# Own rows' output projection in three passes of rounded parts, on eight cores

## The chip, the cores and the metric

The kernel is one program on all 8 cores of one Trainium2 chip (trn2), two dies of four cores. Its time is the device time of the slowest core, in microseconds (us). The engines are named PE (TensorE), DVE (VectorE), ACT (ScalarE), POOL (GpSimd) and SP (SyncE, which issues most DMAs). Each engine works through its own list of instructions in order, and semaphores tie the lists together.

## What is computed

One step of a hybrid encoder: RMSNorm, one input projection to q, k, v, a forget gate and a gate path z for two groups of heads, forgetting attention and stick-breaking attention, then the part that matters here:

```python
def merge(oa, za, ob, zb, gn_a, gn_b, w_out):
    ya = rmsnorm(oa.reshape(b, t, WIDTH_A), gn_a) * jax.nn.silu(za)
    yb = rmsnorm(ob.reshape(b, t, WIDTH_B), gn_b) * jax.nn.silu(zb)
    return jnp.einsum("bte,ed->btd", jnp.concatenate([ya, yb], axis=-1), w_out)
...
        xp = xp + merge(oa, za, ob, zb, out_norm_a[l], out_norm_b[l], w_out[l])
...
    y_prompt = rmsnorm(xp, final_norm_g)
```

`w_out` is 1024 x 1024 in float32. There are 1024 prompt rows and, for each of 8 running streams, 16 new rows with a cache of 2048 earlier ones.

## The kernel before

Each core keeps 128 of the prompt rows as its own (every eighth) and one running stream with its 16 new rows. It projects k and v of all prompt rows, but q and z only of its own and its new rows.

The work of PE is laid out as a list `FILLS` of 76 products, each of which fills one PSUM bank: v by row tiles, k by column blocks, q, and at the end eight z blocks, `("z", 0)` to `("z", 7)`, which are fills 68 to 75 (z0 to z7 below). The function `schedule` (from line 160) hangs further steps behind the fills by number. Every engine runs the same list, fill by fill, and does its own part of each step (`run`, line 477), so a step's number sets its place in the order of every engine at once.

Weights come in 20 chunks of 256 columns (`CHUNKS`), four of them of the output projection (o0 to o3, in the rooms C2, C3, R0a and R0b); `LOAD_AT` says behind which fill SP asks for a chunk. k and v are computed from rounded parts: a high part, float32 rounded to the type F32R, and the rest, the low part; three products (high by high, high by low, low by high) take the place of one float32 product. ACT makes the high parts by a copy, DVE the low ones by a subtraction. q, z and the output projection are float32 products (lines 661, 868 and 891).

Around the change the order is this. Behind z1 to z7, DVE scales a z block out of PSUM (`z_new`, line 1197), ACT takes its sigmoid (line 984), and DVE multiplies both (`szT`, line 1203). `z_new` and `z_sig` have one buffer each, and the z fills alternate between two banks, so z(n+2) waits for DVE's `z_new` of z(n). Between them lie the last head pair's steps: four `turn` steps behind z2 to z5 (PE transposes at line 751, ACT copies the first half at 1037, DVE the second half at 1339 and masks it at 1344) and `values` behind z6 (PE line 776). Behind z6 stands `own_turn(0)` as well: PE transposes the normed rows of the first group (line 851) and DVE multiplies them by the gate into `y_T` (line 1426).

Behind z7, the last fill, `schedule` lists: `s_gate(1)` (DVE, gated new rows, line 1467), `own_norm(1)`, `own_out(0, 0)`, `s_out(0)`, `own_out(0, 1)`, `own_turn(1)`, `s_out(1)`, `s_sum`, `s_end`, `own_out(1, 0)`, `own_out(1, 1)`, `own_end`. `own_out(g, half)` is the own rows' output projection (line 868) for group g of the heads and two of the four o chunks: 8 float32 products of 128 x 256, each of them two records of PE. `s_out` is the same projection of the 16 new rows (line 891), which needs `s_gate(1)`; `s_sum` adds its parts (line 899). After the last product DVE adds the residual rows (line 1434), the final norm's root is taken, and the rows are stored.

Of the kernel before, what the change touches and what calls it, by code (L numbers as in the profile page):

```python
# [24 lines left out]
P = 128  # L25
# [15 lines left out]
NCOL = 256  # L41
# [108 lines left out]
STREAM_AT = [(44, 46, 47), (58, 62, 63)]  # L150

LOAD_AT = {3: 8, 4: 8, 5: 14, 6: 15, 7: 16, 8: 21, 9: 32, 10: 44, 11: 53, 12: 59, 13: 59, 14: 65, 15: 65, 16: 65, 17: 65, 18: 67, 19: 67}
SPLIT_AT = {3: 11, 5: 18, 6: 27, 9: 38, 10: 49, 11: 56}


def schedule():

    after = [[] for _ in FILLS]

    def put(n, *step):  # L160
        after[n].append(step)
# [24 lines left out]
    for p, (scores, turns, values) in enumerate(PAIR_AT):
        for n in range(4):
            put(turns + n, "turn", p, n // 2, n % 2)
    for p, (scores, turns, values) in enumerate(PAIR_AT):
        put(scores, "scores", p)  # L190
        for hh in range(2):
            put(WEIGH_AT.get((p, hh), scores), "weigh", p, hh)
        put(values, "values", p)
        put(values + 1, "keep", p)

    for n, (scores, turn, values) in enumerate(STREAM_AT):
        put(scores, "d_scores", n)
        if n:
            put(scores + 1, "d_scan")
        put(turn, "d_turn", n)  # L200
        for c in range(CH):
            put(values + c // 2, "d_values", n, c)
        put(values + 1, "d_new", n)
        put(values + 2, "d_keep", n)
        put(values + 3, "s_squares", n)
        put(values + 4, "s_norm", n)
    put(16, "store", 0)
    put(AT["v", 2, NT - 1], "store", 1)
    put(PAIR_AT[3][2] + 1, "own_norm", 0)
    put(AT["k", NB - 1, 2] + 1, "clear_ys")  # L210
    put(PAIR_AT[NB - 1][1] + 4, "own_turn", 0)
    put(AT["z", NB // 2 - 1] + 1, "s_gate", 0)
    for c, n in SPLIT_AT.items():
        put(n, "split", c)
    for step in (("s_gate", 1), ("own_norm", 1), ("own_out", 0, 0), ("s_out", 0), ("own_out", 0, 1), ("own_turn", 1), ("s_out", 1),
                 ("s_sum", 0), ("s_sum", 1), ("s_end",), ("own_out", 1, 0), ("own_out", 1, 1), ("own_end",)):
        put(len(FILLS) - 1, *step)
    return after
# [6 lines left out]
def build(nc, io):  # L225
# [3 lines left out]
    def sem(name):  # L229
        return sems.enter_context(nc.semaphore(name))  # L230
# [4 lines left out]
    with sems, ExitStack() as keep:  # L235
# [57 lines left out]
        def region(size):  # L293
            top[0] += size
            return top[0] - size
# [19 lines left out]
        for name, at in (("C0", AT_KB), ("C1", AT_KB + CHUNK), ("C2", AT_KB + 2 * CHUNK), ("C3", AT_KB + 3 * CHUNK),  # L315
                         ("R1a", AT_R1), ("R1b", AT_R1 + CHUNK), ("R0a", AT_R0), ("R0b", AT_R0 + CHUNK)):
            w_raw[name] = place(at, f"w_{name}", [P, KD, NCOL], F32)
        AT_HO = region(4 * KD * MINE)
        h_own = place(AT_HO, "h_own", [P, KD, MINE], F32)
        junk = place(AT_HO, "junk", [P, W], F32)  # L320
# [14 lines left out]
        v_nat = place(AT_V, "v_nat", [P, 2, NT, NCOL], F32)  # L335
        cT = place(AT_V + 4 * NT * NCOL, "cT", [H, KEYS], F32)
        y_T = place(AT_V, "y_T", [P, NB, P], F32)
        PW = KEYS // 2
        AT_PR = region(8 * PW)
        pr = place(AT_PR, "pr", [P, 2, PW], F32)  # L340
# [67 lines left out]
            sem("dv_done"), sem("dn_done"), sem("od_moved"), sem("dotr_ready"), sem("ots_moved"))  # L408
        z_sig_done, z_done = sem("z_sig_done"), sem("z_done")
        oss_done, oms_done, ors_done, on_done = sem("oss_done"), sem("oms_done"), sem("ors_done"), sem("on_done")  # L410
        ont_ready, yt_done = sem("ont_ready"), sem("yt_done")
        ssq_done, sss_ready, sms_step, srs_done = sem("ssq_done"), sem("sss_ready"), sem("sms_step"), sem("srs_done")
        yst_step, ys_zero, new_out, part_moved = sem("yst_step"), sem("ys_zero"), sem("new_out"), sem("part_moved")
        res_loaded = sem("res_loaded")
# [209 lines left out]
        def _(pe):  # L624
# [233 lines left out]
            def own_out(g, half):  # L858

                pe.wait_ge(yt_done, g + 1)  # L860
                if g == 0:
                    wait_moved(pe, len(FILLS) - 2 + half)
                    pe.wait_ge(sc_free, H)
                for c, _ in chunks_at(half):
                    i = w_place(O_CHUNK[c])
                    pe.wait_ge(w_loaded[i], 16 * w_turn(O_CHUNK[c]))
                    for k in range(4 * g, 4 * g + 4):
                        mm = pe.matmul(bank[:, out_bank(c), 0:NCOL], y_T[:, k, :], w_raw[i][:, k, :], start=(k == 0),  # L868
                                       stop=(k == NB - 1), skip_group_check=True)
                    if g:  # L870
                        mm.then_inc(out_ready, 1)

# [42 lines left out]
        def _(act):  # L915
# [172 lines left out]
            def own_end():  # L1088
                act.wait_ge(y_done, 3)
                act.dma_start(io["y_own"][:, W:], y_own[:, W:]).then_inc(stored, 16)  # L1090

            def s_squares(g):
                act.wait_ge(ots_moved, g + 1)
                if g:
                    act.wait_ge(sss_ready, g)
                act.activation(sq_s[:], oT_s[:, 4 * g:4 * g + 4, :], ACT.Square).then_inc(ssq_done, 1)
# [22 lines left out]
            for i in range(1, NX):  # L1119
# [5 lines left out]
                       "mine_squares": mine_squares, "split": split,  # L1125
                       "gates": gates, "gate_sums": gate_sums, "weigh": weigh, "turn": turn,
                       "values": values, "d_scores": d_scores, "d_turn": d_turn, "own_norm": own_norm,
                       "own_out": own_out, "s_squares": s_squares, "s_out": s_out, "s_sum": s_sum, "own_end": own_end})

# [1 line left out]
        def _(dve):  # L1133
# [284 lines left out]
            def own_turn(g):  # L1418
                dve.wait_ge(ont_ready, g + 1)
                dve.wait_ge(z_done, 4 * g + 4)  # L1420
                if g == 0:

                    dve.wait_ge(pv_done, 2 * QUADS - 2)
                    dve.wait_ge(k_stored, 64)
                y = y_T[:, 4 * g:4 * g + 4, :]
                dve.tensor_tensor(y, bank[:, PT, :].rearrange("p (j s) -> p j s", j=4), szT[:, 4 * g:4 * g + 4, 0:OWN], ALU.mult
                                  ).then_inc(yt_done, 1)

            def own_out(g, half):
                if g:  # L1430
# [58 lines left out]
            for i in range(1, NX):  # L1489
# [4 lines left out]
                       "mine_scale": mine_scale, "split": split,  # L1494
                       "past_sums": past_sums, "gates": gates, "gate_logs": gate_logs, "gate_parts": gate_parts, "gate_sums": gate_sums,
                       "weigh": weigh, "turn": turn, "keep": keep_o, "d_scores": d_scores, "d_scan": d_scan, "d_turn": d_turn, "d_new": d_new, "d_keep": d_keep, "own_norm": own_norm,
                       "own_turn": own_turn, "own_out": own_out, "own_end": own_end, "s_norm": s_norm, "s_gate": s_gate,
                       "s_sum": s_sum, "s_end": s_end})


# [197 lines left out]
```

## Time and profile before

| | us |
|---|---|
| median of 3 runs (lowest, highest) | 346.58 (346.37, 346.72) |
| the profiled execution's own time | 346.18 |
| its span, core 3, the slowest | 344.4 |
| the other cores' spans | 341.6 to 343.4 |
| busy: PE, DVE, ACT | 333.7, 157.7, 119.1 |
| chain that ended last: share of PE | 79% |

The span is from the first to the last instruction of the core; the profiled execution took 1.8 us more than that. Times in rows count from the span's start. Busy time of PE is not a measure of work alone, as its products overlap. "Idle before" in brackets is the time that an engine stood still ahead of an instruction, and the name behind the arrow is what ended it.

### The profile page before, as it was taken

How to read it: one execution, taken by the hardware profiler on the slowest of the kernel's cores; microseconds unless marked ns; L12 is line 12 of the kernel's file. 1: busy time of each engine (PE TensorE's matmuls, PEld its weight loads, DVE VectorE, ACT ScalarE, POOL GpSimd, SP SyncE). 2: the span in 40 equal slices, each digit the busy share in tenths (PEclk: the TensorE clock that was granted, in tenths of full speed). 3: DMA queues.
4: the chain of work that ended last, by engine and by line, in shares of the span. 5: the costliest groups of instructions: out<-in, count | busy, mean ns of one | idle time of the engine just before them, and what ended most of it. 6: DMA issues, size and time to landing. Idle time of an engine off the chain costs nothing.

```text
span 344.4 us, 6520 instructions; the slowest of 8 cores (341.6 to 344.4 us)
## 1 busy us (share of the span) xinstructions
PE 333.7 (97%) x2792; PEld 299.1 (87%) x2792; DVE 157.7 (46%) x291; ACT 119.1 (35%) x220; POOL 28.8 (8%) x53
## 2 busy tenths in 40 slices
PE   8999999999989999999999999999999999999993
PEld 8899898998887997998896889989969978999762
DVE  0684845548730523314413338419417463764144
ACT  1685883243311610220200354423205251611121
POOL 8100444000000000000000000120000000300000
PEclk9999999999999999999999999999999999999998
DMA  5979862494210025305003588750007957990002
GB/s 153 291 238 295 293 227 78 167 273 156 78 46 2 2 75 171 122 10 236 3 0 124 176 313 266 256 152 2 0 2 209 309 216 230 295 352 6 2 0 69
DMA packets 17390, 50.73 MB, mean 147 GB/s; under 512 B 3705, under 2 KB 11001, under 8 KB 13258
## 3 DMA queue, kind: packets, MB, share of 16 engines
q1 hardware_dynamic: 17218, 50.06, 44.6%
q8 instruction: 22, 0.36, 0.4%
q10 hardware_dynamic: 144, 0.26, 0.2%
q14 instruction: 6, 0.05, 0.0%
HBM read 48.54 MB, written 1.77 MB: 146 GB/s over the span
## 4 chain that ended last, share of the span: by engine, by line
PE 79%; DMA 6%; SPq 5%; issue 3%; ACT 2%; DVE 2%; POOL 1%; POOLq 0%; DVEq 0%; ACTq 0%
PE bank L686 24%; PE bank L677 20%; PE bank L661 10%; DMA x_nat<-in_x_nat 6%; PE bank L729 4%; PE bank L751 3%; PE bank L776 3%; PE bank L829 2%; PE bank L800 2%; PE bank L868 2%; SPq L520 2%; PE bank L667 2%; SPq L558 2%; PE bank L722 1%; PE bank L891 1%
## 5 line engine op out<-in xcount | busy, mean ns | idle before, releaser
L677 PE MATMUL bank<-w_hiR,hT_hi 128*128 128x256 f32 (+1 forms) x256 | 74.5, 291 | 1.7 <-DVE v_new L1223 0.9
L677 PE MATMUL bank<-w_hiR,hT_lo 128*128 128x256 f32 (+1 forms) x256 | 72.1, 281 | 0.0
L677 PE MATMUL bank<-w_loR,hT_hi 128*128 128x256 f32 (+1 forms) x256 | 72.0, 281 | 0.0
L677 PEld LDWEIGHTS bank<-w_hiR,hT_hi 128*128 128x128 f32 x256 | 48.3, 189 | 4.5 <-issue 3.2
L686 PE MATMUL bank<-hT_hi,w_hiR 128*128 128x346 f32 (+1 forms) x144 | 48.3, 335 | 0.2 <-ACT v_nat L976 0.2
L677 PEld LDWEIGHTS bank<-w_loR,hT_hi 128*128 128x128 f32 x256 | 48.2, 188 | 0.0
L677 PEld LDWEIGHTS bank<-w_hiR,hT_lo 128*128 128x128 f32 x256 | 48.2, 188 | 0.0
L686 PE MATMUL bank<-hT_hi,w_loR 128*128 128x346 f32 (+1 forms) x144 | 46.4, 322 | 0.0
L686 PE MATMUL bank<-hT_lo,w_hiR 128*128 128x346 f32 (+1 forms) x144 | 46.2, 321 | 0.0
L1240 DVE TENSOR_TENSOR kT<-bank,scale_all 128x346 f32<-128x346 f32 (+1 forms) x24 | 12.2, 513 | 47.9 <-PE bank L686 46.3
L976 ACT ACTIVATE v_nat<-bank,x_rs 128x256 f32<-128x256 f32 x32 | 15.3, 477 | 49.5 <-PE bank L677 49.5
L686 PEld LDWEIGHTS bank<-hT_hi,w_hiR 128*128 128x128 f32 x144 | 27.1, 188 | 2.6 <-issue 2.1
L686 PEld LDWEIGHTS bank<-hT_hi,w_loR 128*128 128x128 f32 x144 | 27.1, 188 | 0.5 <-issue 0.5
L686 PEld LDWEIGHTS bank<-hT_lo,w_hiR 128*128 128x128 f32 x144 | 27.1, 188 | 0.0
L661 PE MATMUL bank<-h_own,w_C 128*128 128x144 f32 x192 | 25.6, 289 | 0.0
L661 PEld LDWEIGHTS bank<-h_own,w_C 128*128 128x128 f32 x192 | 24.1, 190 | 1.7 <-issue 1.5
L1322 DVE TENSOR_TENSOR_SCAN om<-om,ahead 128x1024 f32<-128x1024 f32 x8 | 18.3, 2288 | 14.8 <-ACT om L1023 14.8
L1037 ACT ACTIVATE pT<-bank 128x512 f32<-128x512 f32 x16 | 9.6, 598 | 37.8 <-PE bank L751 37.8
L1141 DVE SCALAR_TENSOR_TENSOR hT_lo<-x_raw,g_col,hT_hi 128x256 fp32r<-128x256 f32 x32 | 13.2, 484 | 12.2 <-ACT hT_hi L929 12.2
L1312 DVE TENSOR_REDUCE rowmax<-bank 128x1 f32<-128x1024 f32 x8 | 9.8, 1220 | 19.6 <-PE bank L729 19.6
L1172 DVE TENSOR_TENSOR w_loR<-w_rawR,w_hiR 128x2048 fp32r<-128x2048 f32 x6 | 13.7, 2287 | 9.2 <-ACT w_hiR L957 9.2
L1015 ACT ACTIVATE pr<-bank,negmax 128x1024 f32<-128x1024 f32 x8 | 8.9, 1117 | 24.4 <-DVE negmax L1315 24.0
(222 smaller groups left out, 541.1 us busy)
## 6 DMA issues: line engine op xcount, KB each, us to landing
w_C<-in_w_cat SPq DMA_DIRECT2D x8, 1024.0 KB, 8.8
k_buf<-in_cache_k SPq DMA_DIRECT2D x8, 1024.0 KB, 7.2
v_buf<-in_cache_v SPq DMA_DIRECT2D x8, 1024.0 KB, 11.5
w_rawR<-in_w_cat SPq DMA_DIRECT2D x6, 1024.0 KB, 7.0
x_raw<-in_x_all SPq DMA_DIRECT2D x4, 1024.0 KB, 12.3
x_nat<-in_x_nat SPq DMA_DIRECT2D x8, 512.0 KB, 9.7
w_rawR<-in_w_cat SPq DMA_DIRECT2D x2, 528.0 KB, 10.2
w_rawC<-in_w_cat SPq DMA_DIRECT2D x1, 1024.0 KB, 6.0
```

The costliest lines, as they stand in the source:

```text
L661: mm = pe.matmul(bank[:, b, 0:MINE], w_raw[i][:, k, cols], h_own[:, k, :], start=(k == 0), stop=(k == KD - 1), skip_group_check=True)
L677: mm = pe.matmul(bank[:, b, 0:wide], h[:, k, t * P:t * P + P], w[:, k, 0:wide], start=(k == 0 and m == 0), stop=(k == KD - 1 and m == 2))
L686: mm = pe.matmul(bank[:, b, 0:end - first], w[:, k, cols], h[:, k, first:end], start=(k == 0 and m == 0), stop=(k == KD - 1 and m == 2))
L729: mm = pe.matmul(bank[:, SC + 2 * hh + half, :], qT[rows, p, :], kT[rows, slot, 512 * half:512 * half + 512], start=bool(sb_), stop=True, ...
L751: mm = pe.transpose(bank[:, PT, (j % 4) * wide:(j % 4) * wide + wide], pr[first:P, hh, j * P:j * P + P], ident[first:P, first:P])
L776: mm = pe.matmul(bank[HD * hh:HD * hh + HD, PV, seen:P], v_nat[:, v_slot(p), t, head_cols(p, hh)], pT[:, 1024 * hh + t * P + seen:1024 * h ...
L976: act.activation(v_nat[:, q % 2, t, :], bank[:, b, 0:NCOL], ACT.Copy, scale=scale).then_inc(moved_act, 1)
L1141: dve.scalar_tensor_tensor(out=hT_lo[:, k, xcols(i)], in0=x, scalar=g_col[:, k:k + 1], in1=hT_hi[:, k, xcols(i)].bitcast(F32), op0=ALU.mul ...
L1172: dve.tensor_tensor(w_lo[i][:, :, 0:wide], w_raw[i][:, :, 0:wide], w_hi[i][:, :, 0:wide].bitcast(F32), ALU.subtract).then_inc(wlo_done, 1)
L1240: move = dve.tensor_tensor(kT[:, blk % KT_SLOTS, first:last], bank[:, b, 0:last - first], scale_all[:, first:last], ALU.mult)
L1312: dve.tensor_reduce(rowmax[:, h:h + 1], flat(bank[:, SC + 2 * hh:SC + 2 * hh + 2, :]), AX.X, ALU.max).then_inc(max_done, 1)
L1322: dve.tensor_tensor_scan(x, x, ahead[:, ::-1], 1.0, ALU.mult, ALU.max).then_inc(scan_done, 1)
```

## The change

The four o chunks are split into a high part `o_hi` and a low part `o_lo`, eight half chunks of 128 x 1024 in all, each by one ACT copy and one DVE subtraction. They are put into the room of `hT_hi` and `hT_lo` (the input rows, last read by fill 67), and `w_raw` stays as it is for `s_out`. A new table, `O_SPLIT_AT`, places the eight steps: one behind each of z1 to z4, two behind z5 and two behind z6. The gated own rows are split as well: DVE writes `y_T`, ACT copies it rounded to `y_hi`, DVE subtracts to `y_lo`, and PE waits for that. `own_out` makes 24 F32R products in place of 8 float32 ones.

```diff
+O_SPLIT_AT = (69, 70, 71, 72, 73, 73, 74, 74)
...
+    for n, step in enumerate((c, half) for c in range(QUADS) for half in range(2)):
+        put(O_SPLIT_AT[n], "o_split", *step)
...
+        o_hi = [place(AT_HT + CHUNK * c, f"o_hi{c}", [P, KD, NCOL], F32R) for c in range(QUADS)]
+        o_lo = [place(AT_HT + HT + CHUNK * c, f"o_lo{c}", [P, KD, NCOL], F32R) for c in range(QUADS)]
...
         y_T = place(AT_V, "y_T", [P, NB, P], F32)
+        y_lo = place(AT_V, "y_lo", [P, NB, P], F32R)
+        y_hi = place(AT_V + 4 * NB * P, "y_hi", [P, NB, P], F32R)
...
                 for c, _ in chunks_at(half):
-                    i = w_place(O_CHUNK[c])
-                    pe.wait_ge(w_loaded[i], 16 * w_turn(O_CHUNK[c]))
+                    pe.wait_ge(olo_done, 2 * (c + 1))
                     for k in range(4 * g, 4 * g + 4):
-                        mm = pe.matmul(bank[:, out_bank(c), 0:NCOL], y_T[:, k, :], w_raw[i][:, k, :], start=(k == 0),
-                                       stop=(k == NB - 1), skip_group_check=True)
+                        for m, (y, w) in enumerate(((y_hi, o_hi[c]), (y_hi, o_lo[c]), (y_lo, o_hi[c]))):
+                            mm = pe.matmul(bank[:, out_bank(c), 0:NCOL], y[:, k, :], w[:, k, :], start=(k == 0 and m == 0),
+                                           stop=(k == NB - 1 and m == 2), skip_group_check=True)
...
+            def own_turn(g):
+                act.wait_ge(y_made, g + 1)
+                act.activation(y_hi[:, 4 * g:4 * g + 4, :], y_T[:, 4 * g:4 * g + 4, :], ACT.Copy).then_inc(yhi_done, 1)
+
+            def o_split(c, half):
+                rows, i = slice(KH * half, KH * half + KH), w_place(O_CHUNK[c])
+                if c == 0:
+                    wait_used(act, V_CHUNK[-1])
+                act.wait_ge(w_loaded[i], 16 * w_turn(O_CHUNK[c]))
+                act.activation(o_hi[c][:, rows, :], w_raw[i][:, rows, :], ACT.Copy).then_inc(ohi_done, 1)
...
                 dve.tensor_tensor(y, bank[:, PT, :].rearrange("p (j s) -> p j s", j=4), szT[:, 4 * g:4 * g + 4, 0:OWN], ALU.mult
+                                  ).then_inc(y_made, 1)
+                dve.wait_ge(yhi_done, g + 1)
+                dve.tensor_tensor(y_lo[:, 4 * g:4 * g + 4, :], y, y_hi[:, 4 * g:4 * g + 4, :].bitcast(F32), ALU.subtract
                                   ).then_inc(yt_done, 1)
+
+            def o_split(c, half):
+                rows, i = slice(KH * half, KH * half + KH), w_place(O_CHUNK[c])
+                dve.wait_ge(ohi_done, 2 * c + half + 1)
+                dve.tensor_tensor(o_lo[c][:, rows, :], w_raw[i][:, rows, :], o_hi[c][:, rows, :].bitcast(F32), ALU.subtract
+                                  ).then_inc(olo_done, 1)
```

How the lists of two engines read around it. DVE from z1 to z3 before (z_new and szT are the two instructions of a z block, o_nat and pT belong to the last head pairs):

```order
L1197 TENSOR_TENSOR z_new<-bank,scale_mine 128x144
L1203 SCALAR_TENSOR_TENSOR szT<-z_new,gn_col,z_sig 128x144
L1197 TENSOR_TENSOR z_new<-bank,scale_mine 128x144
L1203 SCALAR_TENSOR_TENSOR szT<-z_new,gn_col,z_sig 128x144
L1354 COPY o_nat<-bank 128x128
L1197 TENSOR_TENSOR z_new<-bank,scale_mine 128x144
L1203 SCALAR_TENSOR_TENSOR szT<-z_new,gn_col,z_sig 128x144
L1339 COPY pT<-bank 128x4x64
L1344 TENSOR_TENSOR pT<-pT,near 128x8x16
```

and in the change:

```order
L1216 TENSOR_TENSOR z_new<-bank,scale_mine 128x144
L1222 SCALAR_TENSOR_TENSOR szT<-z_new,gn_col,z_sig 128x144
L1454 TENSOR_TENSOR o_lo0<-w_C2,o_hi0 128x1024
L1216 TENSOR_TENSOR z_new<-bank,scale_mine 128x144
L1222 SCALAR_TENSOR_TENSOR szT<-z_new,gn_col,z_sig 128x144
L1373 COPY o_nat<-bank 128x128
L1454 TENSOR_TENSOR o_lo0<-w_C2,o_hi0 128x1024
L1216 TENSOR_TENSOR z_new<-bank,scale_mine 128x144
L1222 SCALAR_TENSOR_TENSOR szT<-z_new,gn_col,z_sig 128x144
L1358 COPY pT<-bank 128x4x64
L1363 TENSOR_TENSOR pT<-pT,near 128x8x16
L1454 TENSOR_TENSOR o_lo1<-w_C3,o_hi1 128x1024
```

Each o_lo now stands ahead of the next block's z_new.

ACT from z1 to z4 before (z_sig is a block's sigmoid, pT the copy in a `turn` step):

```order
L984 ACTIVATE z_sig<-z_new 128x144
L1046 ACTIVATE o_T<-bank 128x128
L984 ACTIVATE z_sig<-z_new 128x144
L1037 ACTIVATE pT<-bank 128x512
L984 ACTIVATE z_sig<-z_new 128x144 x2
L1037 ACTIVATE pT<-bank 128x512
```

and in the change:

```order
L992 ACTIVATE z_sig<-z_new 128x144
L1054 ACTIVATE o_T<-bank 128x128
L1109 ACTIVATE o_hi0<-w_C2 128x1024
L992 ACTIVATE z_sig<-z_new 128x144
L1045 ACTIVATE pT<-bank 128x512
L1109 ACTIVATE o_hi0<-w_C2 128x1024
L992 ACTIVATE z_sig<-z_new 128x144
L1109 ACTIVATE o_hi1<-w_C3 128x1024
L992 ACTIVATE z_sig<-z_new 128x144
L1045 ACTIVATE pT<-bank 128x512
L1109 ACTIVATE o_hi1<-w_C3 128x1024
```

Each o_hi stands behind its block's sigmoid and, behind z2 and z4, behind the copy pT.

DVE from z6 to `s_gate(1)`, whose two rows are oT_s and ys, in the change (before, the rows y_lo and o_lo are absent and the rest is the same):

```order
L1216 TENSOR_TENSOR z_new<-bank,scale_mine 128x144
L1222 SCALAR_TENSOR_TENSOR szT<-z_new,gn_col,z_sig 128x144
L1445 TENSOR_TENSOR y_T<-bank,szT 128x512
L1448 TENSOR_TENSOR y_lo<-y_T,y_hi 128x512
L1454 TENSOR_TENSOR o_lo3<-w_R0b,o_hi3 128x1024 x2
L1216 TENSOR_TENSOR z_new<-bank,scale_mine 128x144
L1222 SCALAR_TENSOR_TENSOR szT<-z_new,gn_col,z_sig 128x144
L1373 COPY o_nat<-bank 128x128
L1492 TENSOR_TENSOR oT_s<-oT_s,s_rs 128x64
L1495 TENSOR_TENSOR ys<-oT_s,szT 128x4x16
```

Three long instructions stand between y_T and the z block that the new rows' gate needs.

## Rows read from the trace of the kernel before

**Rows 1.** The page's busy times (share of the span, instructions).

```profile
PE 333.7 (97%) x2792; PEld 299.1 (87%) x2792; DVE 157.7 (46%) x291; ACT 119.1 (35%) x220; POOL 28.8 (8%) x53
```

**Rows 2.** Chain that ended last (start, length in us): 24 F32R products; end.

```profile
287.79 2.83 PE bank L677 x24
...
292.78 3.04 PE bank L677 x24
...
318.38 3.46 PE bank L868 x16
321.83 1.86 PE bank L891 x32
323.70 3.65 PE bank L868 x16
...
329.65 1.76 PE bank L899 x4
```

**Rows 3.** Timeline of DVE (start, length), z1 to the end.

```profile
302.44 1.23 DVE L1327 TENSOR_TENSOR pr<-pr,om 128x1023 f32<-128x1023 f32 x1
303.58 0.30 DVE L1197 TENSOR_TENSOR z_new<-bank,scale_mine 128x144 f32<-128x144 f32 x1
304.28 0.37 DVE L1203 SCALAR_TENSOR_TENSOR szT<-z_new,gn_col,z_sig 128x144 f32<-128x144 f32 x1 [0.39 <-ACT z_sig L984]
...
307.96 0.42 DVE L1339 COPY pT<-bank 128x256 f32<-128x256 f32 x1
308.41 0.29 DVE L1344 TENSOR_TENSOR pT<-pT,near 128x128 f32<-128x128 f32 x1
...
316.34 0.69 DVE L1426 TENSOR_TENSOR y_T<-bank,szT 128x512 f32<-128x512 f32 x1 [0.81 <-PE bank L851]
...
319.74 0.22 DVE L1467 TENSOR_TENSOR ys<-oT_s,szT 128x64 f32<-128x64 f32 x1
...
336.81 0.42 DVE L1434 TENSOR_TENSOR x_own<-bank,x_own 128x256 f32<-128x256 f32 x1 [0.24 <-PE bank L868]
...
338.54 0.42 DVE L1434 TENSOR_TENSOR x_own<-bank,x_own 128x256 f32<-128x256 f32 x1 [0.84 <-PE bank L868]
```

**Rows 4.** Busy time by engine (PE, PEld, DVE, ACT, POOL) from z1's z_new to `s_gate(1)`.

```profile
303.58:319.96 16.38, 16.38 (x150) 15.58 (x150) 7.79 (x26) 4.04 (x12) 0.00 (x0) 1.00 0.40 156
```

**Rows 5.** Timeline of ACT behind z1 and z2.

```profile
303.92 0.32 ACT L984 ACTIVATE z_sig<-z_new 128x144 f32<-128x144 f32 x1 [2.95 <-DVE z_new L1197]
304.15 0.26 ACT L1046 ACTIVATE o_T<-bank 128x128 f32<-128x128 f32 x1
...
305.32 0.58 ACT L1037 ACTIVATE pT<-bank 128x512 f32<-128x512 f32 x1
```

**Rows 6.** Groups by line and shape (count, busy us, mean ns): splits of other weights.

```profile
L957 ACT ACTIVATE w_hiR<-w_rawR 128x2048 fp32r<-128x2048 f32 x6 | 11.4, 1908 | 3.4 <-DMA w_rawR<-in_w_cat 3.4
L1118 ACT ACTIVATE w_hiR<-w_rawR 128x1056 fp32r<-128x1056 f32 x2 | 2.1, 1078 | 0.0
L1172 DVE TENSOR_TENSOR w_loR<-w_rawR,w_hiR 128x2048 fp32r<-128x2048 f32 x6 | 13.7, 2287 | 9.2 <-ACT w_hiR L957 9.2
```

**Rows 7.** Timeline of PE: one v product, then steps of the last head pair.

```profile
281.70 0.28 PE L677 MATMUL bank<-w_hiR,hT_lo 128*128 128x256 f32 x1
...
306.87 0.46 PE L751 MATMUL bank<-ident,pr 64*128 64x64 f32 x4
...
309.32 0.60 PE L751 MATMUL bank<-ident,pr 128*128 128x128 f32 x4
```

**Rows 8.** DMA issues from 270 us on: the last o chunk (KB, us to landing).

```profile
w_R0b<-in_w_cat SPq DMA_DIRECT2D x1, 1024.0 KB, 14.6
```

**Rows 9.** Timeline of SP: the issue of that chunk.

```profile
296.73 0.58 SPq L517 DMA_DIRECT2D w_R0b<-in_w_cat  x1
```

**Rows 10.** Busy time by engine and granted clock (third number from the right), two stretches.

```profile
97.00:98.00 1.00, 0.12 (x2) 0.00 (x0) 0.85 (x4) 0.24 (x1) 0.00 (x0) 1.00 0.00 0
...
342.00:343.00 1.00, 0.00 (x0) 0.00 (x0) 0.00 (x0) 0.00 (x0) 0.00 (x0) 0.50 1.04 389
```

More of the change, by code:

```diff
@@ L410, in build @@
         oss_done, oms_done, ors_done, on_done = sem("oss_done"), sem("oms_done"), sem("ors_done"), sem("on_done")
-        ont_ready, yt_done = sem("ont_ready"), sem("yt_done")
+        ont_ready, yt_done, y_made, yhi_done = sem("ont_ready"), sem("yt_done"), sem("y_made"), sem("yhi_done")
+        ohi_done, olo_done = sem("ohi_done"), sem("olo_done")
         ssq_done, sss_ready, sms_step, srs_done = sem("ssq_done"), sem("sss_ready"), sem("sms_step"), sem("srs_done")
@@ L1127, in _ @@
                        "values": values, "d_scores": d_scores, "d_turn": d_turn, "own_norm": own_norm,
-                       "own_out": own_out, "s_squares": s_squares, "s_out": s_out, "s_sum": s_sum, "own_end": own_end})
+                       "own_out": own_out, "s_squares": s_squares, "s_out": s_out, "s_sum": s_sum, "own_end": own_end, "own_turn": own_turn, "o_split": o_split})
         @block_.vector
@@ L1496, in _ @@
                        "weigh": weigh, "turn": turn, "keep": keep_o, "d_scores": d_scores, "d_scan": d_scan, "d_turn": d_turn, "d_new": d_new, "d_keep": d_keep, "own_norm": own_norm,
-                       "own_turn": own_turn, "own_out": own_out, "own_end": own_end, "s_norm": s_norm, "s_gate": s_gate,
+                       "own_turn": own_turn, "o_split": o_split, "own_out": own_out, "own_end": own_end, "s_norm": s_norm, "s_gate": s_gate,
                        "s_sum": s_sum, "s_end": s_end})
```

## The prediction, made before the result was known

> **What bounds the kernel now.** I read the page's busy times first: PE is busy for 333.7 us, 97% of the span [rows 1], so a change that shortens PE's work can pay wherever nobody else is waited for, and one that makes PE wait costs at once. Next the chain that ended last, for the stretch that the change touches: from 318 us on it runs through PE line after line, the own projection (L868), the new rows' projection (L891), the own projection again, the sum (L899) [rows 2], and from 331.41 to 338.50 the second group's own projection; DVE's last add starts right behind it, at 338.54 [rows 3]. Then the timelines of DVE and ACT from z1 on [rows 3, 5], because the change puts all its new work there, and the busy times of that stretch [rows 4]. The reader should see two things. Over 303.58 to 319.96 DVE is busy for 7.79 of 16.38 us and ACT for 4.04, so both look half empty. But each z block goes from DVE to ACT and back: z_new at 303.58, its sigmoid at 303.92, szT at 304.28 after a wait of 0.39. Work put behind one block delays the next block's round trip.
>
> **What PE saves.** Eight float32 products of 128x256 take 3.46 to 3.65 us, and the second group's 16 take 7.09 (331.41 to 338.50). 24 F32R products of the same shape, for v, take 2.83 to 3.04 us [rows 2], 0.122 each. So `own_out(0, 0)` and `own_out(0, 1)` become 24 x 0.122 = 2.93, a gain of 0.53 and 0.72, and the second group becomes 48 x 0.122 = 5.86 plus 0.16 for the last one to drain (a record is 0.28 long [rows 7], the next starts 0.12 behind it), 6.02, a gain of 1.07. In all 2.3 us of PE. DVE can just follow at the end: its last adds waited 0.24 and 0.84 for PE [rows 3], 1.08 against the 1.07 that PE gains.
>
> By the Trainium skill, FP8 and Floating Point Precision, section TensorE Precision Notes, a true float32 product takes four passes of the array, so three should take three quarters. The rows say 0.82 (0.366 of 0.444 us a product); with three quarters the last two terms would gain 0.8 us more and the sum below would end 0.8 us lower. I take the rows.
>
> **What DVE and ACT get.** Eight o_hi copies of 128x1024 on ACT. Nearest rows: 1.908 us for 2048 columns and 1.078 for 1056 [rows 6]; I take 1.05, with 0.95 (half of the long one) and 1.08 as ends. Eight o_lo subtractions on DVE: 1.23 us for 128x1023, and the next instruction starts 1.14 behind it (302.44 to 303.58) [rows 3]; I take 1.14 from start to start, with 1.05 (half of 2.287 [rows 6], less the same 0.09 of overlap) and 1.23 as ends. y_hi and y_lo, 128x512: about 0.58 (as pT [rows 5]) and 0.69 (as y_T [rows 3]). An edge from DVE to ACT or back costs 0.03 to 0.04 (303.88 to 303.92).
>
> The sum of DVE alone is already over: 7.79 + 8 x 1.14 + 0.7 = 17.6 us of work in a stretch of 16.4 [rows 4]. Order makes it worse. o_hi stands behind the sigmoid of its own block, o_lo waits for o_hi, and the next z_new is queued behind o_lo on DVE, the next sigmoid behind that. Nothing of one block's split overlaps the next. I follow the loop from z_new of z1, 303.58, whose start is unchanged, from each z_new to the next (0.34 from z_new to the sigmoid, 0.23 more until ACT is free):
>
> - z1: 0.34 + 0.23 + o_T 0.26 + o_hi 1.05 + 0.04 + o_lo 1.14 = 3.06
> - z2: 0.57 + pT 0.58 (0.03 of it overlapped) + 1.05 + 0.04 + 1.14 = 3.35
> - z3: 0.57 + 1.05 + 0.04 + 1.14 = 2.80
> - z4: as z2, 3.35
> - z5: szT at 0.71, then 0.28, the copy pT 0.45, the mask 0.21, two o_lo 2.28 (their o_hi ran meanwhile) = 3.93
> - z6: 0.71 + 0.28 + y_T 0.73 + y_hi 0.58 + o_hi 1.05 + 0.04 + two o_lo 2.28 = 5.67
> - z7: 0.71 + 0.28 + o_nat 0.20 + `s_gate(1)` 0.47 = 1.66
>
> Together 23.8 us: `s_gate(1)` ends at 327.4, where it ended at 319.96 before (319.74 + 0.22).
>
> **Who waits.** PE would do a z block and its turn in 2.45 us (306.87 to 309.32 [rows 7]) and the loop takes 2.8 to 3.4, so PE stands still: at the transposes of 306.87 for ACT's pT, at those of 309.32 for DVE's mask [rows 7], at `values` for the last mask, at `own_out(0, 0)` for y_lo, which ends at about 323.2, and at `s_out(0)` for `s_gate(1)`. That is five pauses of 1.0 to 1.5 us. Only the last counts in the sum: `s_out(0)` starts at 327.5 (0.1 to take up the work, an estimate from the 0.03 to 0.04 of the edges above and a weight load) instead of 321.83. The 0.53 us saved in `own_out(0, 0)` vanish in front of it.
>
> From there on nothing holds PE. `own_turn(1)` needs the norm of the second group, which starts right behind `s_gate(1)`, and PE is busy meanwhile for 1.86 + 2.93; y_T, y_hi and y_lo of the second group (0.73 + 0.62 + 0.69 = 2.0 us) lie beside `s_out(1)` and the sum (1.86 + 1.76 [rows 2]), and DVE's add of the new rows, queued behind y_lo, comes after that sum anyway. If that cover were gone, up to 2.0 us would be added. The loads cost nothing new: o3, the last, lands 14.6 us after its issue at 296.7, at 311.3 [rows 8, 9], and its o_hi comes at about 322; SP's order is as before, and the rooms of the input rows are free since 296.
>
> **The sum.** +5.67 (`s_out(0)` from 321.83 to 327.5) - 0.72 - 1.07 = +3.9 us. Against the profiled execution's own time, 346.18, that is 350.1; this execution lies 0.4 under the median of the runs, 346.58, and from that it is 350.5. I forecast 350.3. With the ends of the prices, five o_hi and eight o_lo on the path give -0.5 - 0.7 and +0.15 + 0.7, so +2.7 to +4.8: 348.9 to 351.4.
>
> **The rivals.**
>
> *The splits fit in.* DVE and ACT fill their gaps, `s_gate(1)` stays ahead of `s_out(0)`, and PE's gain of 2.3 us shows: 344.2. For it: both engines are half empty [rows 4]. Against it: DVE's own sum leaves it over by 1.3 us, which the slack of 1.8 between 319.96 and 321.83 would just take, but only if DVE never waited, and it waits 0.39 for each of seven sigmoids with nothing placed in between [rows 3]. It decides at the first o_lo: o_hi and o_lo together would have to take under about 1.6 us and not 2.2. Chance 0.05.
>
> *ACT is not in the way.* If o_hi were done by the time DVE asks for it, DVE's work plus its seven waits would end at 319.96 + 1.3 + 2.7 = 324.0, 3.4 us before the loop above, and the kernel at +0.5: 346.9. Against it stands ACT's order: o_hi of a block cannot pass the sigmoid that waits for DVE. Chance 0.06, half of it within 0.2% of no change.
>
> *The long instructions slow each other.* ACT and DVE read and write 128x1024 at the same time and PE streams; if each of the 13 took 0.1 to 0.2 more than its price, 1.3 to 2.6 us are added: 351.6 to 352.9. For it: nothing much, since the splits of the input weights ran beside PE at the same prices [rows 6]. Chance 0.07.
>
> *PE's clock falls.* The granted clock is 1.00 (2.4 GHz) in a stretch with 0.88 us of idle PE (97 to 98) and 0.50 (1.2 GHz) at 342 to 343, when PE had been idle since 338.5 [rows 10]. The five pauses, 1.0 to 1.5 us each, lie between the two, much nearer to the first. If the clock fell for the second group's 48 products, they would cost 5.9 us more: 356.2. The Trainium skill, Perfetto Trace Analysis, section Matmul Optimizations, says that PE scales its power with use and that matmuls should come back to back, which speaks against this change; by it the time would be that 356.2. The row of 97 to 98 shows no fall. Chance 0.05.
>
> **How the numbers follow.** My forecast has 0.77, the rivals 0.05, 0.06, 0.07 and 0.05. About 0.2% (0.7 us) is what a measurement of this kernel can tell from no change. Faster by more: the first rival and 0.01 of the second, 0.06. Within: 0.03 of the second. Slower: the rest, 0.91. The range runs from 348.7, under the low end of the prices, to 352.4, into the third rival; it leaves out the first two and the last, 0.16, and the top of the third.
>
> **What would show it.** In the profile of the changed kernel: o_hi rows of about 1.05 us and o_lo rows of about 1.23; z_new to z_new 2.8 to 3.4 us from z1 to z5; PE idle before two of the transposes, `values`, the first own product and the first of the new rows' products, put down to ACT and DVE; `s_gate(1)` ending near 327.4; 24 products of `own_out` in 2.9 us; granted clock 1.00 until the last product. The prediction is wrong if `s_out(0)` starts before 325, if PE's pauses are not there, or if the products of the own rows do not come 0.12 us apart.

## The result, and the profile after

| | us |
|---|---|
| kernel before, median of 5 runs | 346.47 (346.37 to 346.72) |
| changed kernel, median of 5 runs | 349.91 (349.83 to 350.3) |
| ratio, 95% interval | 1.0105 (1.0093 to 1.0116): +3.6 us |
| profiled execution: own time, span of core 6, the slowest | 349.83, 348.0 |

The change made the kernel slower by 3.6 us, where 3.9 were forecast (349.91 against 350.3). The 3.6 is the ratio less one, times the kernel before, here and in the tables below; the two medians lie 3.4 apart. Executions in which one die ran at a lower clock and some per cent longer are left out of every ratio. Below are the rows that answer to those of before. On the page, the busy times and the shares of the chain that ended last:

```profile
PE 331.6 (95%) x2820; PEld 299.1 (86%) x2824; DVE 167.8 (48%) x301; ACT 127.7 (37%) x230; POOL 29.0 (8%) x53
...
PE 82%; DVE 6%; issue 5%; ACT 3%; DMA 2%; POOLq 0%; DVEq 0%; POOL 0%; SPq 0%; ACTq 0%
```

PE is busy for less than before (333.7 [rows 1]) in a longer span; DVE and ACT have 10.1 and 8.6 us more. How they lie in the chain of waits (start, length), from z1 on:

```profile
303.59 0.31 DVE z_new L1216
...
304.16 0.26 ACT o_T L1054
304.41 0.95 ACT o_hi L1109
305.37 0.02 issue
305.39 0.04 DVE o_lo L1454
305.43 1.11 issue
306.53 0.31 DVE z_new L1216
...
326.76 0.23 DVE ys L1495
326.99 0.04 issue
327.04 1.93 PE bank L899 x32
328.97 3.07 PE bank L876 x24
...
334.34 1.76 PE bank L907 x4
```

Before, the chain ran on PE alone here, from 286 to 331 us, up to the rows of [rows 2]. Three of its pieces, around the blocks z2 and z3:

```profile
306.94 0.39 PE bank L751 x4
307.33 2.16 PE bank L661 x16
309.49 0.44 PE bank L751 x4
```

Now it goes from DVE to ACT and back for seven z blocks and comes to PE only with `s_out(0)` at 327.04 (321.83 before). (The 1.11 of "issue" behind the 0.04 of o_lo is the rest of that o_lo: it lasts until the next z_new, which stands behind o_lo in DVE's list.) The timeline of DVE shows the same loop with its waits in brackets:

```profile
302.45 1.23 DVE L1346 TENSOR_TENSOR pr<-pr,om 128x1023 f32<-128x1023 f32 x1
303.59 0.30 DVE L1216 TENSOR_TENSOR z_new<-bank,scale_mine 128x144 f32<-128x144 f32 x1
...
305.39 1.22 DVE L1454 TENSOR_TENSOR o_lo<-w_C,o_hi 128x1024 fp32r<-128x1024 f32 x1 [0.74 <-ACT o_hi L1109]
306.53 0.30 DVE L1216 TENSOR_TENSOR z_new<-bank,scale_mine 128x144 f32<-128x144 f32 x1
...
322.11 0.69 DVE L1448 TENSOR_TENSOR y_lo<-y_T,y_hi 128x512 fp32r<-128x512 f32 x1 [0.70 <-ACT y_hi L1102]
323.05 2.36 DVE L1454 TENSOR_TENSOR o_lo<-w_R0b,o_hi 128x1024 fp32r<-128x1024 f32 x2 [0.25 <-ACT o_hi L1109]
325.33 0.30 DVE L1216 TENSOR_TENSOR z_new<-bank,scale_mine 128x144 f32<-128x144 f32 x1
...
326.76 0.22 DVE L1495 TENSOR_TENSOR ys<-oT_s,szT 128x64 f32<-128x64 f32 x1
...
333.90 0.69 DVE L1448 TENSOR_TENSOR y_lo<-y_T,y_hi 128x512 fp32r<-128x512 f32 x1 [0.70 <-ACT y_hi L1102]
...
342.07 0.42 DVE L1462 TENSOR_TENSOR x_own<-bank,x_own 128x256 f32<-128x256 f32 x1
...
343.90 0.88 DVE L1478 TENSOR_SCALAR y_own<-y_own,y_rs 128x512 f32<-128x512 f32 x2 [0.67 <-POOL y_rs L1533]
```

From z_new to z_new it takes 2.94 us for z1 (303.59 to 306.53) and then 3.27, 2.77, 3.27, 3.91 and 5.58. The second group's y_lo, at 333.90, lies under PE's sum (334.34 in the chain), and the last add, at 342.07, starts right behind the last product. Two rows of ACT's timeline give the sizes of the copies:

```profile
304.31 1.05 ACT L1109 ACTIVATE o_hi<-w_C 128x1024 fp32r<-128x1024 f32 x1
...
321.44 0.63 ACT L1102 ACTIVATE y_hi<-y_T 128x512 fp32r<-128x512 f32 x1 [0.87 <-DVE y_T L1445]
```

And PE's timeline, its pauses in brackets:

```profile
307.73 0.46 PE L759 MATMUL bank<-ident,pr 64*128 64x64 f32 x4 [0.78 <-ACT pT L1045]
...
311.62 0.63 PE L759 MATMUL bank<-ident,pr 128*128 128x128 f32 x4 [1.27 <-issue]
...
317.66 1.36 PE L784 MATMUL bank<-pT,v_nat 128*64 128x128 f32 x32 [0.91 <-issue]
...
322.86 0.39 PE L876 MATMUL bank<-o_hi,y_hi 128*128 128x256 f32 x1 [1.18 <-DVE y_lo L1448]
323.08 0.28 PE L876 MATMUL bank<-o_lo,y_hi 128*128 128x256 f32 x1
323.20 0.28 PE L876 MATMUL bank<-o_hi,y_lo 128*128 128x256 f32 x1
...
327.04 1.93 PE L899 MATMUL bank<-w_C,ys 128*32 128x256 f32 x32 [1.04 <-DVE ys L1495]
...
341.75 0.28 PE L876 MATMUL bank<-o_hi,y_lo 128*128 128x256 f32 x1
```

The products come 0.12 us apart, as the v products do (24 in 2.83 us [rows 2]), and PE stands still five times. In the same view of the kernel before, `s_out(0)`, `own_out(0, 1)` and the second group's products start here:

```profile
321.76 1.93 PE L891 MATMUL bank<-w_C,ys 128*32 128x256 f32 x32
323.63 1.99 PE L868 MATMUL bank<-w_R0a,y_T 128*128 128x256 f32 x8
331.33 3.72 PE L868 MATMUL bank<-w_C,y_T 128*128 128x256 f32 x16
```

The timeline has a step of PE start a little sooner than the chain has it (321.76 against 321.83), as the chain counts from the end of the step in front. Busy times and the granted clock of the loop:

```profile
303.59:326.98 23.39, 18.27 (x165) 16.92 (x164) 17.30 (x35) 12.12 (x21) 0.00 (x0) 1.00 0.31 115
```

Of 23.39 us DVE works 17.30, the work that the prediction summed (17.6), and ACT 12.12. Neither is full: they wait for each other. The clock is 1.00 in spite of the pauses.

### The profile page after: what moved, and what is told of

The parts are those of the page before. It is cut to its first block, busy times and chain, and to the rows that moved or that the text cites. A ratio compares the mean times of both kernels' runs of the same rounds, so it can differ in the third digit from the quotient of the medians.

```text
span 348.0 us, 6602 instructions; the slowest of 8 cores (345.5 to 348.0 us)
## 1 busy us (share of the span) xinstructions
PE 331.6 (95%) x2820; PEld 299.1 (86%) x2824; DVE 167.8 (48%) x301; ACT 127.7 (37%) x230; POOL 29.0 (8%) x53
## 4 chain that ended last, share of the span: by engine, by line
PE 82%; DVE 6%; issue 5%; ACT 3%; DMA 2%; POOLq 0%; DVEq 0%; POOL 0%; SPq 0%; ACTq 0%
PE bank L694 27%; PE bank L685 27%; PE bank L669 5%; PE bank L737 4%; PE bank L759 3%; DMA x_raw<-in_x_all 2%; PE bank L784 2%; PE bank L837 2%; PE bank L808 2%; PE bank L675 2%; PE bank L732 1%; DVE o_lo L1454 1%; ACT o_hi L1109 1%; PE bank L899 1%; PE bank L826 1%
## 5 line engine op out<-in xcount | busy, mean ns | idle before, releaser
L685 PEld LDWEIGHTS bank<-w_hiR,hT_hi 128*128 128x128 f32 x256 | 49.0, 192 | 5.9 <-issue 4.6
L685 PEld LDWEIGHTS bank<-w_loR,hT_hi 128*128 128x128 f32 x256 | 48.9, 191 | 0.0
L685 PEld LDWEIGHTS bank<-w_hiR,hT_lo 128*128 128x128 f32 x256 | 48.9, 191 | 0.0
L1331 DVE TENSOR_REDUCE rowmax<-bank 128x1 f32<-128x1024 f32 x8 | 9.8, 1220 | 19.6 <-PE bank L737 19.6
L759 PE MATMUL bank<-ident,pr 128*128 128x128 f32 (+1 forms) x128 | 17.0, 254 | 2.0 <-issue 1.3
```

Of the source, the lines that this page charges most:

```text
L685: mm = pe.matmul(bank[:, b, 0:wide], h[:, k, t * P:t * P + P], w[:, k, 0:wide], start=(k == 0 and m == 0), stop=(k == KD - 1 and m == 2))
L759: mm = pe.transpose(bank[:, PT, (j % 4) * wide:(j % 4) * wide + wide], pr[first:P, hh, j * P:j * P + P], ident[first:P, first:P])
L1331: dve.tensor_reduce(rowmax[:, h:h + 1], flat(bank[:, SC + 2 * hh:SC + 2 * hh + 2, :]), AX.X, ALU.max).then_inc(max_done, 1)
```

## The experiments

Two measures stand beside each other. The cores reach the end of the kernel's list at different times in every kernel (the mask product below starts at 299.7 to 303.0 us), and a late core mostly sets the run; and the runs of one kernel spread by up to 2.4 us (343.15 to 345.58 in one of them). So each run also has its **stretch**: from the start of DVE's last mask product (128x1023, 302.45 above, 302.44 in [rows 3]) to the end of DVE's last instruction (344.78 above, 341.25 before). The last row of DVE before:

```profile
340.37 0.88 DVE L1450 TENSOR_SCALAR y_own<-y_own,y_rs 128x512 f32<-128x512 f32 x2 [0.67 <-POOL y_rs L1505]
```

In every profile the stretch is the same on all 8 cores within 0.03 us, but for the two rows below that give two figures.

| kernel | ratio to the kernel before (95%) | us | stretch | against 38.81 |
|---|---|---|---|---|
| before | | | 38.81 | |
| changed | 1.0105 (1.0093, 1.0116) | +3.6 | 42.33 | +3.52 |
| changed, again | 1.0110 (1.0092, 1.0128) | +3.8 | 42.34 | +3.53 |
| splits only | 1.0129 (1.0111, 1.0147) | +4.5 | 42.57 | +3.76 |
| no low parts | 0.9958 (0.9943, 0.9973) | -1.5 | 36.85 | -1.96 |
| no high parts | 1.0015 (1.0001, 1.0030) | +0.5 | 39.43 | +0.62 |
| low parts later | 1.0079 (1.0059, 1.0099) | +2.7 | 39.89 or 41.4 to 41.5 | +1.08 or +2.6 to +2.7 |
| low parts later, again | 1.0076 (1.0062, 1.0091) | +2.6 | 39.89 or 41.4 to 41.6 | +1.08 or +2.6 to +2.8 |
| the same, 20 products in the pause | 1.0086 (1.0067, 1.0104) | +3.0 | 41.32 | +2.51 |
| the same, 10 products | 1.0022 (1.0012, 1.0032) | +0.8 | 39.90 | +1.09 |
| interleaved | 0.9955 (0.9937, 0.9972) | -1.6 | 36.82 | -1.99 |
| interleaved, again | 0.9946 (0.9935, 0.9958) | -1.9 | 36.82 | -1.99 |
| interleaved, 46 products at the start | 0.9947 (0.9931, 0.9964) | -1.8 | 36.82 | -1.99 |
| float32, only the order of the end | 0.9999 (0.9982, 1.0016) | 0.0 | 38.76 | -0.05 |

**Splits only.** The o splits stay, nobody uses them; the products are float32 again and y is not split:

```diff
-                    pe.wait_ge(olo_done, 2 * (c + 1))
+                    i = w_place(O_CHUNK[c])
+                    pe.wait_ge(w_loaded[i], 16 * w_turn(O_CHUNK[c]))
...
-                        for m, (y, w) in enumerate(((y_hi, o_hi[c]), (y_hi, o_lo[c]), (y_lo, o_hi[c]))):
+                        mm = pe.matmul(bank[:, out_bank(c), 0:NCOL], y_T[:, k, :], w_raw[i][:, k, :], start=(k == 0),
...
```

> The eight weight splits stay at their places on ACT and DVE, the own rows' projection stays in float32 and the gated rows are not split. Serial loop (my theory: z_new, sigmoid, o_hi, o_lo, next z_new, one behind the other): the loop from z1 to s_gate(1) still takes over 22 us instead of 16.4 (no y_hi, y_lo in it), s_gate(1) ends near 325.8, and the kernel is +3.9 us against before (3.5 to 4.4). Rival, the splits fit into the gaps of ACT and DVE and it is the F32R products or the row splits that cost: within 0.7 us of before.

+3.76 in the stretch, inside what was expected, and +4.5 (3.8 to 5.1) by the runs, 0.1 outside: the splits alone cost all of it. PE makes its old products and still stands still at the same places:

```profile
307.76 0.46 PE L759 MATMUL bank<-ident,pr 64*128 64x64 f32 x4 [0.78 <-ACT pT L1045]
...
311.64 0.63 PE L759 MATMUL bank<-ident,pr 128*128 128x128 f32 x4 [1.27 <-issue]
...
325.56 1.93 PE L899 MATMUL bank<-w_C,ys 128*32 128x256 f32 x32 [0.35 <-DVE ys L1492]
```

`s_out(0)` comes 1.5 us sooner than in the changed kernel, because the loop holds no y_hi and y_lo. So of PE's gain the splitting of y inside the loop gives most back: changed and splits only differ by 0.24 us of stretch.

**No low parts.** DVE's eight subtractions are left out and o_hi takes the place of o_lo in the second pass; everything else stays:

```diff
-                    pe.wait_ge(olo_done, 2 * (c + 1))
+                    pe.wait_ge(ohi_done, 2 * (c + 1))
...
-                        for m, (y, w) in enumerate(((y_hi, o_hi[c]), (y_hi, o_lo[c]), (y_lo, o_hi[c]))):
+                        for m, (y, w) in enumerate(((y_hi, o_hi[c]), (y_hi, o_hi[c]), (y_lo, o_hi[c]))):
...
-                        "own_turn": own_turn, "o_split": o_split, "own_out": own_out, "own_end": own_end, "s_norm": s_norm, "s_gate": s_gate,
+                        "own_turn": own_turn, "own_out": own_out, "own_end": own_end, "s_norm": s_norm, "s_gate": s_gate,
```

> DVE's eight o_lo subtractions are left out; the second pass takes o_hi in their place, so the own rows' part of y misses its low weight part. ACT's copies, the row splits and all 96 products stay. Serial loop: with nothing of the split on DVE the z blocks follow PE again, PE's pauses go, and the products' whole gain shows: -2.4 us against before (-1.8 to -2.6), so 5.9 below the changed kernel. Rival, the F32R products, the row splits or the pauses' effect on the clock cost more than they save: at or above before.

-1.96 in the stretch, inside what was expected, and -1.5 (-2.0 to -0.9) by the runs, 0.3 outside. With DVE's half of the loop gone, ACT's eight copies cost nothing that shows, and most of PE's gain of 2.3 us does. Some 0.3 of it is lost ahead of `own_out(0, 0)`, which starts 0.06 us behind the end of y_lo (317.22) and, counted from the stretch's start, 0.27 later than before.

**No high parts.** ACT's eight copies are left out; DVE's o_lo becomes the raw weights added to themselves, which waits only for their load, and stands in all three passes:

```diff
-                dve.wait_ge(ohi_done, 2 * c + half + 1)
-                dve.tensor_tensor(o_lo[c][:, rows, :], w_raw[i][:, rows, :], o_hi[c][:, rows, :].bitcast(F32), ALU.subtract
...
+                dve.wait_ge(w_loaded[i], 16 * w_turn(O_CHUNK[c]))
+                dve.tensor_tensor(o_lo[c][:, rows, :], w_raw[i][:, rows, :], w_raw[i][:, rows, :], ALU.add
```

> ACT's eight o_hi copies are left out; DVE instead adds the raw weights to themselves, an instruction of the same shape that waits for the load alone, and all three passes read that, so the own rows' y is of other weights. Serial loop: DVE's own work is left (about 1.2 us an o_lo) with its waits for the sigmoids, s_gate(1) ends near 324.0 instead of 327.0, and the kernel is +0.6 us against before (0.2 to 1.1). Rival, DVE's length alone is what binds and ACT's order costs nothing: as the changed kernel, +3.4. Rival, long instructions on both engines slow each other: o_lo rows clearly under the 1.22 us that they took beside o_hi.

+0.62 and +0.5: DVE's work alone is a little too long, the alternation with ACT makes the other 2.9 us. Whether the long instructions slow each other can be read from this run and the next. (The changed kernel's first four o_lo don't show it: each starts when its o_hi has ended, 305.39 against 304.31 + 1.05, and the next o_hi comes behind it. They take 1222 to 1226 ns.) Groups by line and shape (lowest, median, highest ns), first this run, without an o_hi beside them:

```profile
L1456 DVE TENSOR_TENSOR o_lo<-w_C x4: 1212/1217/1218, 304.7 to 312.3; 128x1024 fp32r<-128x1024 f32 x4
```

and in the run with low parts later, where an o_hi runs beside three of the four (one from 305.69 to 306.75, its o_lo from 305.84):

```profile
L1458 DVE TENSOR_TENSOR o_lo<-w_C,o_hi x4: 1216/1218/1220, 305.8 to 313.9; 128x1024 fp32r<-128x1024 f32 x4
```

The medians are 1 ns apart, and o_hi takes 1.04 to 1.06 us there and 1.04 to 1.05 in the changed kernel: they don't.

**Low parts later.** Each o_lo moves one z block back, so that it need not wait for the o_hi in front of it:

```diff
+O_HI_AT = {0: 69, 1: 70, 2: 71, 3: 72, 4: 73, 5: 73, 6: 74, 7: 74}
+O_LO_AT = {0: 70, 1: 71, 2: 72, 3: 73, 4: 74, 5: 74, 6: 75, 7: 75}
```

> The same work, each o_lo one z block later on DVE, each o_hi where it was on ACT. Serial loop: DVE no longer waits for o_hi, the waits for the sigmoids and DVE's sum remain, s_gate(1) ends near 324.5, PE pauses only ahead of s_out(0), and the kernel is +1.0 us against before (0.5 to 1.5), 2.4 under the changed kernel. Rival, the amount of work on DVE sets the time whatever its order: +3.4 as the changed kernel.

A miss by the runs: +2.7. The loop did what was expected (20.9 us, and the stretch is +1.08 on cores 3, 5, 6 and 7), but on cores 0, 1, 2 and 4 the stretch is 1.5 to 1.6 us longer. With the pauses at the z blocks gone, PE's lost time is one pause ahead of `s_out(0)`. Two cores of this one execution, 1 and then 5, PE's timeline:

```profile
324.34 3.28 PE L903 MATMUL bank<-w_C,ys 128*32 128x256 f32 x32 [2.97 <-DVE ys L1499]
...
324.83 1.93 PE L903 MATMUL bank<-w_C,ys 128*32 128x256 f32 x32 [2.97 <-DVE ys L1499]
```

The same pause, and `s_out(0)` takes 3.28 us on one and 1.93 on the other. (On the other slow cores it takes 2.38 to 3.52, and the products behind it the rest.) The busy times of 325 to 326 on both cores, with the granted clock third from the right:

```profile
325.00:326.00 1.00, 1.00 (x16) 0.47 (x11) 0.49 (x1) 0.00 (x0) 0.00 (x0) 0.50 0.00 0
...
325.00:326.00 1.00, 1.00 (x24) 0.59 (x20) 0.49 (x1) 0.00 (x0) 0.47 (x1) 1.00 0.00 0
```

On core 1 the clock is at half (1.2 GHz) and PE makes 16 records in the us, on core 5 at full (2.4 GHz) and makes 24. By the Trainium skill, Perfetto Trace Analysis, section Matmul Optimizations, PE scales its power with use, so that matmuls should come back to back: this run agrees on four cores of eight, and the changed kernel, with pauses of 0.78 to 1.27 us and clock 1.00, shows no fall.

**The pause filled.** To see whether the clock is the whole difference, products that nobody reads went into that pause:

```diff
+                if half == 0:
+                    for _ in range(KEEP):
+                        pe.matmul(bank[:, SC, 0:P], ones[:], ident[:], start=True, stop=True, skip_group_check=True)
                 pe.wait_ge(yst_step, 4)
```

First 20 of them.

> The kernel with each low part one z block later, and 20 products of a 128 x 128 identity (0.12 us each, 2.4 us together, results read by nobody) put between own_out(0, 0) and s_out(0), where PE stood still for about 2.9 us. Theory (the pause let PE's granted clock fall to half on some cores, which made s_out(0) and the products behind it 1.3 to 1.7 us longer): granted clock 1.00 from 316 to 335 us on all cores, s_out(0) back at 1.9 to 2.0 us on the slowest core, and the kernel at +0.9 us against the kernel before (0.4 to 1.4), where it was at +2.7 without them. Rival (the lengthening came from elsewhere, such as the later low parts): still +2.2 to +3.0.

Half a miss, by my sizing: a float32 product is two records, so 20 products were 40 records and 4.46 us, 1.5 more than the pause, and the kernel stayed at +3.0. The clock was 1.00 on all cores and `s_out(0)` took 1.93 us on all of them. Then 10, beside the unfilled kernel on the same chip:

> The kernel with each low part one z block later and 10 products of a 128 x 128 identity, results read by nobody, ahead of s_out(0). In the run with 20 of them the granted clock stayed at 1.00 on all cores and s_out(0) took 1.93 us, but the 20 products made 40 records and 4.46 us, about 1.5 us longer than the pause of 2.97 us that they were to fill. 10 of them are 20 records and about 2.3 us, shorter than the pause. Theory (of the +2.7 us of the kernel with later low parts, 1.3 to 1.7 are the fallen clock behind the pause): s_out(0) 1.93 us on all cores, starting as early as without the products, and +0.9 to +1.6 us against the kernel before, 1 us or more under the same kernel without them on the same chip. Rival (the clock falls on cores that have time to spare, the slowest core's time comes from elsewhere): within 0.5 us of the same kernel without them.

> The kernel with each low part one z block later once more, on the chip of the run with 10 products in the pause, as the mark for it: +2.7 us against the kernel before (+2.1 to +3.3), the granted clock at half behind the pause of 2.97 us on some of the cores, with s_out(0) at 3 us or more there and 1.93 us on the others.

Core 0, the slowest, with 10 products:

```profile
321.80 2.40 PE L898 MATMUL bank<-ident,ones 128*128 128x128 f32 x20
324.94 1.93 PE L907 MATMUL bank<-w_C,ys 128*32 128x256 f32 x32 [0.74 <-DVE ys L1503]
```

`s_out(0)` took 1.93 us on all cores, the stretch is 39.90 on all, and the kernel is at +0.8 (0.4 to 1.1), 0.1 better than expected. Without the products it was at +2.6 on the same chip, with `s_out(0)` at 1.93 us on four cores and 2.46 to 3.59 on the other four, where 3 or more had been expected. Adding useless work to PE took 1.8 us off. That confirms the clock as the cause of this miss.

**Interleaved.** All parts of the change stay, in another order. Four o_lo stand between a block's z_new and its szT, where DVE waits for the sigmoid anyway and the bank is already free; each o_hi is made a block or more ahead; the last halves go behind `own_norm(1)`, and `own_out(0, 1)` behind `own_out(1, 0)`:

```diff
+O_HI_AT = {0: 68, 1: 68, 2: 69, 3: 70, 4: 72, 5: 73}
+O_LO_AT = {2: 71, 4: 73}
+O_LO_IN = {1: (0,), 2: (1,), 4: (3,), 7: (5,)}
...
                         dve.tensor_tensor(z_new[:], bank[:, b, 0:MINE], scale_mine[:], ALU.mult).then_inc(moved_dve, 1)
+                        for i in O_LO_IN.get(blk, ()):
+                            o_split(*divmod(i, 2))
                         dve.wait_ge(z_sig_done, blk + 1)
```

> All parts of the change stay, but no step waits in a circle: the high halves 0 to 5 are made one or more z blocks ahead of the low ones, four low halves stand in DVE's order between a z block's z_new and its szT (where DVE waited for the sigmoid anyway, and z_new has already freed the bank), two in later blocks, and the halves 6 and 7 behind own_norm(1); own_out(0, 1) moves behind own_out(1, 0). Theory (the change lost its time in the alternation of DVE and ACT, and its products are faster): PE's pauses ahead of the z blocks' steps under 0.4 us each, s_out(0) starting within 0.6 us of where it did before (321.8), granted clock 1.00 up to 335 us, the kernel at -2.2 us against the kernel before (-1.2 to -2.8). Rival (16.1 us of splits can't be placed beside the other work in any order): +1 us or more.

-1.99 in the stretch in three profiles, -1.6 (-2.2 to -1.0) and, again, -1.9 by the runs. It beats both kernels. DVE's timeline at z1 and z2:

```profile
303.19 0.30 DVE L1220 TENSOR_TENSOR z_new<-bank,scale_mine 128x144 f32<-128x144 f32 x1
303.40 1.21 DVE L1460 TENSOR_TENSOR o_lo<-w_C,o_hi 128x1024 fp32r<-128x1024 f32 x1
304.54 0.36 DVE L1228 SCALAR_TENSOR_TENSOR szT<-z_new,gn_col,z_sig 128x144 f32<-128x144 f32 x1
305.00 0.31 DVE L1220 TENSOR_TENSOR z_new<-bank,scale_mine 128x144 f32<-128x144 f32 x1
```

No bracket stands behind any of them: DVE waits for neither sigmoid nor o_hi, and z_new follows z_new after 1.81 us. The trace lists no wait of PE from 302 to 326 us; `s_out(0)` starts 19.11 us behind the stretch's start (19.32 before, 24.59 in the changed kernel). The order of the end by itself is worth nothing:

> The kernel before, with float32 products, and only own_out(0, 1) moved behind own_out(1, 0): what the order of the last products is worth by itself. Theory: nothing, PE has the same work in another order, 0.0 us against the kernel before (-0.4 to +0.4). Rival: the order alone is what gains, -1.2 us or more.

**The mark, and a try at the beginning.** The changed kernel was run again beside these:

> The changed kernel once more, on the chip of these runs, as the mark for them: +3.6 us against the kernel before (+3.2 to +4.0).

The core that sets the time is often one that shows a fallen clock near the start. In the changed kernel core 6 stands still for 2.13 us ahead of its first weight product at 14.86 and has a granted clock of 0.50 from 15 to 18 us; core 0 stands for 1.23 us and has 1.00. So the last try lengthened the row of empty products that PE begins with:

```diff
-WARM = 42
+WARM = 46
```

> The interleaved order once more, on the chip of the run with 46 products at the start, as the mark for it: -1.6 us against the kernel before (-1.0 to -2.2).

> The interleaved order, and the products of ones by identity with which PE begins are 46 instead of 42 (eight records of 0.11 us, 0.9 us more; their result is read by nobody). In the profiles so far some cores show a granted clock of 0.50 for 3 to 4 us from about 15 us on: in the changed kernel cores 5 and 6, whose PE stood still for 1.99 and 2.13 us between these products and the first product of the weights, and not core 0, which stood for 1.23 us. They are about 1 to 2 us late ever after and set the kernel's time. Theory: with 0.9 us more of such products those pauses end under 1.4 us, the granted clock is 1.00 from 10 to 20 us on all cores, and the slowest core is earlier: -2.4 us against the kernel before (-1.8 to -3.0), 0.5 us or more under the interleaved order alone. Rival (the cores without a pause start 0.9 us later and become the slowest, or the spread between cores comes from elsewhere): within 0.4 us of the interleaved order alone.

The theory fell. The clock was 1.00 from 10 to 20 us on all eight cores of the profile with 46, where two of the eight of the other had 0.83. Yet the time is the same, 0.9947 against 0.9946. In that profile core 6 reached the stretch latest, at 303.0, with no fall of the clock at the start. What else makes cores late there was not traced and stays open.

## Why the prediction was right, and where its sizes were off

- **What PE saves.** The products came 0.12 us apart as forecast. `own_out(0, 1)` took 3.07 us in the chain, not 2.93, and so gained 0.58 and not 0.72: the first of the 24 is followed after 0.22 us, not 0.12. The second group took 6.01 us (336.02 to 342.03; 6.02 forecast), but it gained 1.16 and not 1.07: the forecast took its start before from the chain (331.41), and the timeline has it at 331.33, 7.17 us in all. By the Trainium skill, FP8 and Floating Point Precision, section TensorE Precision Notes, a float32 product takes four passes; an estimate from that for three is 0.75. The estimate does not fit here: the second group's 6.01 of 7.17 us is 0.84.
- **Prices of the splits.** o_hi 1.05 and o_lo 1.14 from start to start, as forecast; y_hi 0.63 where 0.58 was forecast, y_lo 0.69 as forecast.
- **The loop.** From z_new to z_new, block by block, 2.94, 3.27, 2.77, 3.27, 3.91, 5.58 and 1.65 us (the last to the end of `s_gate(1)`), where 3.06, 3.35, 2.80, 3.35, 3.93, 5.67 and 1.66 were forecast: 23.4 for 23.8. The step that was mis-sized is the handing over inside ACT: the sum let o_hi start only 0.57 us plus a full o_T or pT behind z_new, and ACT starts o_hi before the copy in front of it has ended (304.16 + 0.26 is 304.42, o_hi starts at 304.31). That it is a loop was shown by taking either half out: without o_lo the stretch loses 5.48 us, without o_hi 2.90, and with both in another order 5.51.
- **Who waits.** Five pauses, at the five places named. 0.78, 0.91 and 1.04 to 1.27 for 1.0 to 1.5. `s_out(0)` starts at 327.04, not 327.5.
- **The tail.** y_T, y_hi and y_lo of the second group lay under `s_out(1)` and the sum, and DVE's last adds followed PE.
- **The sum.** +5.27 (`s_out(0)` from 19.32 to 24.59 us behind the stretch's start) - 0.58 - 1.16 = +3.53 for +3.9; the stretch says +3.52 and the runs +3.6. The forecast's first term, +5.67, was 0.4 too long, nearly all of it the loop.
- **The rivals.** "ACT is not in the way" did not happen, but its price, +0.5, is what the run without o_hi gave. "The long instructions slow each other" is out: o_lo takes 1216 to 1220 ns with an o_hi beside three of four and 1212 to 1218 with none. "PE's clock falls" is out for this change and was the miss in the very next kernel: it came behind a pause of 2.97 us, on some cores only, and behind none of the change's 0.78 to 1.27. "The splits fit in" was thought nearly impossible because DVE waits at each sigmoid; the interleaved order puts o_lo into just that wait, and they fit.

## What to carry to other kernels

Two engines that are each half empty do not take work that goes from one to the other: follow the round trip per block, not the busy share. The same work fits if the producer's half is made a block ahead and the consumer's half stands in a wait that the engine has anyway, behind the instruction that frees the bank. When waits are moved together, look at the pause that they make on PE: five of 0.78 to 1.27 us left the clock at full here, one of 2.97 did not on four cores of eight.

## What was not expected of the hardware

- After the same pause of 2.97 us PE's granted clock was at half for about 3 us on some cores of one execution and at full on others (4 of 8 in both runs of that kernel), which made 1.5 to 1.7 us; 10 empty products in the pause prevented it on all cores.
- The run's time is noisier than the work: but for the kernel of the first point, the stretch from the last mask product to the end repeats within 0.03 us on all cores of a profile, while the cores reach it up to 2.9 us apart (299.84 to 302.69 in one).
